# A two-layer decoder trunk: earlier loads in the outputs, looser query waits, and gate chunks in halves

**Profiler page.** One profiled execution on the slowest core, in us unless ns is written; L12 is line 12 of the kernel. 1 busy time (PEld: TensorE's weight loads), 2 busy tenths in 40 slices (PEclk: granted clock), 3 DMA queues, 4 the chain that ended last, 5 costly groups with the idle time before them and its releaser, 6 DMA issues. The chain is left out here.

```text
span 2864.5 us, 39693 instructions
## 1 busy us (share of the span) xinstructions
PE 2805.4 (98%) x13562; PEld 1653.8 (58%) x13562; DVE 1728.2 (60%) x4511; ACT 1071.0 (37%) x3094; POOL 641.9 (22%) x1352
## 2 busy tenths in 40 slices
PE   8999999999999999989999999999999999999998
PEld 6446666555566666644464466666555666666443
DVE  4337988767777433355433379887677774333565
ACT  4234444344455444510033334443334553455000
POOL 1002333112123244510000023331111232354100
PEclk9999999999999999999999999999999999999999
DMA  6101111111110012051320011111111000211421
GB/s 239 45 23 47 45 45 34 36 36 48 33 33 25 23 53 89 16 160 52 126 106 23 23 42 45 48 36 37 37 47 39 25 27 21 89 52 32 166 90 44
DMA packets 91999, 160.10 MB, mean 56 GB/s; under 512 B 11601, under 2 KB 67553, under 8 KB 90009
## 3 DMA queue, kind: packets, MB, share of 16 engines
q1 hardware_dynamic: 91800, 157.57, 16.7%
HBM read 123.34 MB, written 32.08 MB: 54 GB/s over the span
## 5 line engine op out<-in xcount | busy, mean ns | idle before, releaser
L1325 PE MATMUL ps_s<-xT,w_ring 128*128 128x348 f32 (+4 forms) x3616 | 1122.8, 462 | 8.0 <-ACT feat L1551 2.0
L1325 PEld LDWEIGHTS ps_s<-xT,w_ring 128*128 128x128 f32 x3616 | 667.3, 190 | 381.7 <-issue 93.4
L1604 ACT ACTIVATE arena<-ps_t 16x32 f32<-16x32 f32 (+3 forms) x1048 | 367.6, 374 | 289.5 <-PE ps_t L1396 275.9
L1591 ACT ACTIVATE arena<-arena,small 128x1040 f32<-128x1040 f32 (+8 forms) x544 | 371.9, 684 | 201.0 <-DVE small L1938 200.8
L1631 DVE MAX8 small<-score 128x8 f32<-128x1040 f32 (+6 forms) x448 | 376.2, 840 | 9.9
L1633 DVE MATCH_REPLACE8 score<-small,score 128x1040 f32<-128x1040 f32 (+6 forms) x448 | 369.9, 826 | 0.0
L2054 POOL TENSOR_SCALAR strips<-arena,small 128x16 f32<-128x16 f32 x384 | 106.8, 278 | 882.4 <-DVE small L1950 882.4
L1396 PE MATMUL ps_t<-ident,arena 128*128 128x128 f32 (+1 forms) x2016 | 299.0, 278 | 4.5 <-ACT arena L1604 3.9
L1369 PE MATMUL ps_s<-feat 64*128 64x272 f32 (+12 forms) x1680 | 294.6, 453 | 0.0
L1396 PEld LDWEIGHTS ps_t<-ident,arena 128*128 128x128 f32 (+1 forms) x2016 | 225.2, 140 | 108.0 <-issue 61.6
L2057 POOL TENSOR_SCALAR arena<-arena,small 128x1024 f32<-128x1024 f32 (+7 forms) x384 | 286.1, 745 | 0.0
(11 more groups left out here) (253 smaller groups left out, 2792.0 us busy)
## 6 DMA issues: line engine op xcount, KB each, us to landing
w_ring<-in_w_feat SPq DMA_DIRECT2D x78, 512.0 KB, 3.5
mixed<-mixg SPq DMA_DIRECT2D x128, 128.0 KB, 1.7
score<-resid SPq DMA_DIRECT2D x16, 512.0 KB, 5.8
feat<-mixed SPq DMA_DIRECT2D x16, 512.0 KB, 6.4
arena<-in_w_out SPq DMA_DIRECT2D x4, 1536.0 KB, 8.5
resid<-score SPq DMA_DIRECT2D x9, 512.0 KB, 3.0
cT<-falls SPq DMA_DIRECT2D x8, 520.0 KB, 4.6
feat<-falls SPq DMA_DIRECT2D x8, 520.0 KB, 5.4
```

What stands on the lines that cost most here:

```text
L1325: mm = pe.matmul(ps_s[:, bank, 0:w], w_ring[:, wt % 2, k, :], xT[:, k, c0:c0 + w], start=(k == 0), stop=(k == KT - 1))
L1591: nc.scalar.activation(p, p, ACT.Exp, scale=-1.0, bias=nm[:, e:e + 1], accum_out=psums[0:M, st % 4, e:e + 1]).then_inc(S["exp_done"], 1)
L1604: a = nc.scalar.activation(dst, src, ACT.Copy)
```

**Timings so far.**

| what | value |
|---|---|
| time, median of 3 (lowest to highest) | 2864.02 us (2862.51 to 2864.72) |
| the profiled execution's own time | 2866.26 us |
| its span | 2864.5 us |
| TensorE busy | 2805.4 us (98%) |
| VectorE busy | 1728.2 us (60%) |
| ScalarE busy | 1071.0 us (37%) |
| GpSimd busy | 641.9 us (22%) |
| mean granted TensorE clock | 0.996 |

**Task.**

```python
def hybrid_layer(x, ...):
    h = split_cols(x @ w_in)
    ...
    out_a = causal_dense_attention(qa, ka, va, key_valid, HEAD_DIM ** -0.5, decay)
    out_b = mla_attention(h['b_cq'], h['b_ckv'], h['b_kr'], g_q, g_kv, w_uq, w_ukv, pos, key_valid)
    ...
    out_c = dsa_sparse_attention(...)            # top 256 keys, picked by an indexer
    ...
    out_d = sliding_window_sink_attention(...)
    mixed = jnp.concatenate([
        out_a * jax.nn.silu(h['a_g']), out_b * jax.nn.silu(h['b_g']),
        out_c * jax.nn.silu(h['c_g']), out_d * jax.nn.silu(h['d_g'])], axis=-1)
    y = mixed @ w_out
    return layer_norm(ALPHA * x + y, ln_g, ln_b)
```

**Modification.** In the outputs the mixed heads of the plain blocks (0 and 7 in layer 0, 7 in layer 1) are loaded before the first projection, block 7's residual has an item of its own (`yx`), and the four loads for the first seven products (`yp`, q = 0) are issued one block earlier in layer 0. The queries of C's later pairs and of the indexer's first tile are waited for in two portions. The last two latents' transposes in D's last pair stand one step later. In B's second and third pairs the gate's three chunks go in six halves at steps 0 to 5, and the next pair's query chunks at 6, 7 and 8. C's last pair has its gate halves at steps 0 to 5, and the tail after C takes up to two output parts in a step. GpSimd zeroes a margin of `near` again before layer 1 (`nz`, not shown).

```diff
@@ halves
-        for c in (2, 1, 0) if what == "G" else range(3):
+        def begin(c, begun):
+            if what == "Q" and c == 0:
+                self.early = dict(self.ready)
+            begun.update(self.chunk(l, wt, what, c, k1=KT // 2, **kw))
+
+        for c in (2, 1, 0):
             begun = {}
-            out.append(lambda c=c, begun=begun: begun.update(self.chunk(l, wt, what, c, k1=KT // 2, **kw)))
+            out.append(lambda c=c, begun=begun: begin(c, begun))
             out.append(lambda begun=begun: self.add(**dict(begun, k0=KT // 2, k1=KT)))
@@ outputs
-        self.add("yr", l=l, b=ORDER[0], ln=self.n["ln"])
+        lns = self.n["ln"]
+        self.add("yr", l=l, b=ORDER[0], ln=lns)
+        plain = (0, ORDER[1]) if more else ORDER[1:2]
+        by = {b: self.take("yy") for b in plain}
+        for n, b in enumerate(plain):
+            self.add("yl", l=l, b=b, yy=by[b], ln=lns + 1 + n, residual=n == 0)
         self.add("ws", l=l)
         for fn in self.y_parts:
             fn()
-        self.layer_norm(l, ORDER[0], first=True, last=False)
-        for b in (0, ORDER[1]) if more else ORDER[1:2]:
-            yy = self.take("yy")
-            self.add("yl", l=l, b=b, yy=yy, ln=self.n["ln"])
-            if b:
-                self.add("yp", l=l, q=0, two=PAIRS[0])
+        self.layer_norm(l, ORDER[0], first=True, last=False, yy=by[plain[0]] - 1)
+        for n, b in enumerate(plain):
+            yy = by[b]
+            if n == 0:
+                self.add("yp", l=l, q=0, two=PAIRS[0], plain=yy)
+            if n:
+                self.add("yx", l=l, b=b, ln=lns + 1 + n)
             for fn in self.y_half(l, b, yy, 0) + self.y_half(l, b, yy, 1):
                 fn()
             if b:
                 self.add("us", l=l, q=0)
-            self.layer_norm(l, b, first=False, last=False)
+            self.layer_norm(l, b, first=False, last=False, yy=yy)
@@ index
         for p in range(NP):
+            whole = dict(self.ready)
             for i in range(NB - 1, 1, -1):
...
-                         ready=sorted(self.ready.items()) if i == NB - 1 else [])
+                         ready=sorted(self.early.items()) if p == 0 and i == NB - 1 else
+                         sorted(whole.items()) if i == NB - 1 or (p == 0 and i == 5) else [])
@@ pair
-        for idx, work in enumerate(self.tile(l, "G", br=br, p=p) if br != "C" else []):
-            put(idx, work)
+        if br == "B" and p in (1, 2):
+            for idx, work in enumerate(self.halves(l, "G", br=br, p=p)):
+                put(idx, work)
+        else:
+            for idx, work in enumerate(self.tile(l, "G", br=br, p=p) if br != "C" else []):
+                put(idx, work)
...
-                for b in (NB - 1, NB - 2):
-                    put(0, lambda b=b: self.latent(l, b))
                 for idx in (1, 2):
                     fill[idx].insert(0, lambda c=idx - 1: self.q_rope(l, 0, c, bank=self.free_bank()))
+                for b in (NB - 1, NB - 2):
+                    put(1, lambda b=b: self.latent(l, b))
...
-                for idx, work in zip((3, 5, 7) if p else (3, 4, 5), self.q_latent(l, p + 1)):
+                for idx, work in zip((6, 7, 8) if p else (3, 4, 5), self.q_latent(l, p + 1)):
                     put(idx, work)
...
-            for idx, work in zip((0, 0, 1, 1, 2, 3), self.halves(l, "G", br=br, p=p)):
+            for idx, work in zip((0, 1, 2, 3, 4, 5), self.halves(l, "G", br=br, p=p)):
                 put(idx, work)
...
+        whole, late_q = dict(self.ready), br == "C" and p > 0
...
-                     nb=self.take("nb") if br == "C" else None, ready=sorted(self.ready.items()) if idx == 0 else [])
+                     nb=self.take("nb") if br == "C" else None, ready=sorted(self.early.items()) if idx == 0 and late_q else
+                     sorted(whole.items()) if idx == 0 or (i == 3 and late_q) else [])
@@ flush
             self.probabilities(s, 1)
+            if len(more) > 2:
+                more.pop(0)()
@@ SyncE
-                    if ln is not None:
+                    if ln is not None and it["residual"]:
                         block_done(sp, ln - 2)
                         load_residual(l, b, ln)
+                elif kind == "yx":
+                    block_done(sp, it["ln"] - 2)
+                    load_residual(l, it["b"], it["ln"])
                 elif kind == "yp":
                     q, two = it["q"], it["two"]
                     if q == 0:
-                        sp.wait_ge(S["y_full"], 2 * it["upto"]["yy"] - 2)
+                        sp.wait_ge(S["y_full"], 2 * it["plain"])
```

More of the change, by code:

```diff
@@ L277, in group, with layer_norm @@
         return dict(g=g, bank=bank, free=self.banks([bank], ("pj_" + by, k + 1)), nth=k + 1)
-    def layer_norm(self, l, b, first, last, stored=False):
+    def layer_norm(self, l, b, first, last, stored=False, yy=None):
         ln = self.take("ln")
@@ L282, in layer_norm @@
         self.ln_block.append(b)
-        self.add("ln", l=l, b=b, ln=ln, first=first, last=last, stored=stored, own=False,
+        self.add("ln", l=l, b=b, ln=ln, first=first, last=last, stored=stored, own=False, yy=yy,
                  xprev=self.xt_end.get(ln - 2))
@@ L458, in outputs @@
                 self.x_transpose(l, b)
+                if b == 3:
+                    self.add("nz", l=l + 1, xt=self.xt_of[(l + 1, b)])
                 self.token_block(l + 1, "TC", done)
@@ L1727, in _ @@
                         half = slice(512 * j, 512 * (j + 1))
-                        yh = 2 * (it["upto"]["yy"] - 1) + j
+                        yh = 2 * it["yy"] + j
                         dve.wait_ge(S["y_full"], yh + 1)
@@ L1993, in _ @@
                     pool.wait_ge(S["ln_rs"], it["ln"] + 1)
+                elif kind == "nz":
+                    pool.wait_ge(S["t_full"], it["xt"])
+                    link(nc.gpsimd.memset(near[:, :, :, 0:N_META], 0.0))
                 elif kind == "cr" or kind == "tm" and it["what"] == "TB" and it["b"] < NB - 2:
```

**After the run.** Faster: a run takes 0.62% less time than it did.

| | before | after |
|---|---|---|
| median (lowest to highest), 4 runs each | 2864.37 us (2862.51 to 2866.50) | 2845.93 us (2844.64 to 2847.37) |
| ratio, with 95% interval | | 0.9938 (0.9925 to 0.9950) |
| span of the profiled execution | 2864.5 us | 2845.6 us |
| TensorE busy | 2805.4 us | 2800.3 us |
| TensorE not busy (span minus busy) | 59.1 us | 45.3 us |

The medians differ by 18.4 us, the profiled spans by 18.9 us. Of the latter, 13.8 us is idle time of TensorE and 5.1 us is busy time, with 13562 matmuls in both.

A forecast was written before the change was run, and what follows sets the result against it. TensorE was taken to set the time nearly everywhere, so only its idle stretches, about 59 us, and clock slowing could be won back. Terms sum to 15.4 us, about 14 after reappearing waits: 2850 us, range 2842 to 2858.

The forecast's parts named there:

- Block 7's load: Layer 0's outputs: loading block 7's mixed heads beside block 0's removes the wait and slow matmuls, 5.5 + 2.3 = 7.8 us.
- D's latents: D's last pair: two waits for the normalised latents go when the transposes move one step on, 2.3 us.
- The looser query waits: C's later queries and the indexer's first query chunk, waited for only when read, free most of 1.9 and 1.3 us.
- The tail of C: One more output part covers the 1.13 us wait, and about as much in layer 1: 1.5 us together.
- a little to reappear on ScalarE's copies: Over the whole run, some of the summed 15.4 us returns as waits on ScalarE's copies, leaving about 14 us.
- B: Spread gate halves may take 2 us of the values' waits; the last query chunk may return half: 1 us counted.
- The sum: Whole kernel: 7.8 + 2.3 + 2.8 + 1.5 + 1 = 15.4 us, about 14 after some waits reappear.

**Why the prediction was right, and where its terms were off.**

The forecast was 2850 us (2842 to 2858) and faster; 2845.93 us was measured. The main cause is that TensorE, which does the same matmuls in both kernels, waits 13.8 us less in a run (59.1 us of its span not busy before, 45.3 us after). The largest single piece is one wait of 5.5 us for block 7's mixed heads in layer 0's outputs, together with the half-speed matmuls after it. With the outputs' loads moved alone, the kernel took 2857.8 us against 2864.6 us.

**Block 7's load, forecast 7.8 us: right.** The load stood in the queue behind block 8's normalisation; issued before the first projection, it was there in time. The wait and the slow matmuls went as forecast: eight matmuls took 5.91 us after the wait, and 3.70 us once it was gone. That is 5.5 + 2.2 = 7.7 us, and the part alone measured 6.8 us (4.6 to 10 by the ratio's interval). That the slow matmuls come from the idle time is shown, not argued: when six needless products filled the wait in the kernel before, the granted clock over the eight matmuls was 1.00 instead of 0.62 and they took 3.70 us, with the transfers at 328 GB/s instead of 333. And in four other kernels that left the load where it was, waits of 4.2 to 6.6 us were followed by eight matmuls that took 5.40 to 6.48 us. The Trainium skill, "TensorE: Matmul & The Clock Gate", section "HAM oscillation — how this bites in real kernels", describes such a case: a wait for a transfer lets the clock gate fall back, so that the work after the wait starts slowly. The trace agrees, with 5.91 us against 3.70 us.

**D's latents, forecast 2.3 us: right.** Both waits are gone once the transposes stand one step later; that and the looser query waits together, without the rest, measured 4.0 us, of which the waits for the latents and the indexer's queries make 3.6. The 2 us waits at the end of the same pair, ahead of the products with the values, remained in both layers.

**The looser query waits, forecast most of 1.9 and 1.3 us: half wrong.** The indexer's 1.3 us went. C's six waits of 0.3 us did not move at all, with the looser waits alone or with everything. The step that failed is that these waits were taken for waits on the data. The first scores of such a pair come in three products, and the first of these writes two banks, one of them the bank in which the last query chunk is projected just before. It cannot be written until ScalarE has copied that chunk out, whoever needs the data and when. That is read from the plan and from the unchanged row; moving the chunk to another bank was not tried. The Trainium skill, "Perfetto Trace Analysis", section "Matmuls", advises that independent matmul groups rotate through different PSUM banks, so that one group's evacuation overlaps the next group's matmuls. The trace agrees: where two groups share a bank here, the second waits 0.3 us each time.

**The tail of C, forecast 1.5 us: the term was too small, and another was missing.** The waits ahead of the products with the values fell in the two tails from 3.2 to 0.5 us, 2.7 us. The prediction left out that C's last pair also spreads its gate halves over six steps; the waits ahead of the probabilities' transposes there, 2.4 us, all went. But TensorE now reaches the outputs before their transfers, and 0.9 us came back as a wait for output weights in layer 0 and 1.5 us as a wait for block 7's mixed heads in layer 1. The prediction expected a little to reappear on ScalarE's copies; it reappeared mostly on transfers. With C's last pair and tail changed alone, and the loads left where they were, the wait at block 7 in layer 0 grew from 5.5 to 6.6 us, so the earlier load is also what lets the tail's gain through.

**B, forecast 1 us: about right in size, but partly by luck, since other items made it up.** The halves took away the transposes' waits, 1.6 us, which the prediction had not counted; the values' waits in B fell by about 1 us; and the query chunk at step 8 makes the next pair's first scores wait 0.3 us at six places instead of two, 1.3 us more. With B's chunks respaced alone the kernel gained 2.4 us, with an interval that reaches no change at all (ratio 0.9983 to 1.0002); its waits net 1.6 us. Of the four parts timed alone it gained least, though the intervals overlap.

**The sum, forecast about 14 us: too small by 4.4 us, and near in part by luck.** TensorE's idle time was to fall by 13.1 us of waits, less some 1.4 us that would reappear; it fell by 13.8 us. But C's queries gave nothing, the transposes' waits (3.9 us in C and B) and 1.2 us more in the tails were not counted, and 2.4 us came back on transfers. That these errors nearly cancel is luck. The busy time was to fall by 2.3 us, and in the profiles it fell by 5.1, of which block 7 explains 2.2. Another 1.7 us is a stretch at a lower clock at the end of D in layer 1, behind a wait for the values that the change left alone (2.06 us before, 2.05 after). Before, six matmuls behind it took 3.41 us and the next four 0.94 us (granted clock 0.89 from 2180 to 2190 us); after, they took 2.02 and 0.60 us. It is not tied to a part of the change: from 2180 to 2190 us the granted clock was 0.83 with the outputs' loads moved alone and with B's chunks respaced alone, and 1.00 with C's last pair and tail changed alone, though D was the same in all three. The last 1.2 us of busy time is not explained, and how much of the medians' difference such stretches make is open.

**What to carry to other kernels.**

Where TensorE sets the time, a wait for a transfer can cost more than its length, through the slow matmuls behind it; here 5.5 us cost 7.7. It need not: behind the 1.5 us that TensorE still waits for block 7's heads in layer 1, the eight matmuls took 3.70 us. Look in the queue's order for what holds such a load back: this one stood behind another block's normalisation that it did not need. Before loosening a wait for data, look whether the bank that is written next holds the same chunk, since then the wait stays.

**What the runs showed of the hardware that was not expected.**

The granted clock falls after waits much shorter than block 7's, but not every time. At the end of D in layer 0 TensorE waits 1.93 to 1.96 us for the values before the change, after it and with B's chunks respaced alone, and the granted clock of the 20 us from 740 to 760 us was 0.94, 0.91 and 1.00. These are the wait and the six matmuls that follow the values, in the same order:

```profile
756.21 1.09 PE L1413 MATMUL ps_o<-arena 128*64 128x256 f32 x12 [1.93 <-ACT arena L1604]
757.23 3.47 PE L1342 MATMUL ps_s<-cT,vw 128*128 128x348 f32 x6
```

```profile
753.63 1.22 PE L1440 MATMUL ps_o<-arena 128*64 128x256 f32 x12 [1.96 <-ACT arena L1631]
754.78 3.53 PE L1369 MATMUL ps_s<-cT,vw 128*128 128x348 f32 x6
```

```profile
755.74 1.09 PE L1417 MATMUL ps_o<-arena 128*64 128x256 f32 x12 [1.93 <-ACT arena L1608]
756.76 2.02 PE L1346 MATMUL ps_s<-cT,vw 128*128 128x348 f32 x6
```

The same six matmuls take 3.47, 3.53 and 2.02 us. Even the wait of 1.33 us for D's latents in layer 0 was followed by slow matmuls in two profiles, with the outputs' loads moved alone and with needless products in block 7's wait: sixteen matmuls there took 5.73 and 5.56 us, and 4.84 us in the kernel before.

So a wait that a change leaves alone can show the slow stretch in one profile and not in another. One and the same kernel shows it too: of the 26 executions of the kernel before, the seven longest (2867.11 to 2870.49 us) had a mean granted clock of 0.994 to 0.996, and the other nineteen (2861.05 to 2865.07 us) of 0.996 to 0.998. That is worth remembering where single profiles are compared by a few microseconds.
